# A streaming encoder layer on eight cores: next tile's x on GpSimd's queue, block-wise squares, projections in two pairs of banks, small products kept apart when late

## The diff under test

Four things change. The x of the next tile is issued from GpSimd's program instead of SyncE's (once all weights are cast), and the square of each of its four blocks is a step of its own, planned 10 us behind its load. The projections use banks 0, 1 and 2, 3 in turn, where they used banks 0 and 1. In the plan, a step of a stream may not follow the last one of the same stream sooner than the `room` of that one; only `ws`, `wt` and `cv` have more room (1.65 to 4.95 us) than their TensorE time and 0.3. The step `yd` gets a token TensorE time and so is no longer taken at once. While GpSimd doesn't yet do the roots, VectorE makes the four of a tile in one go.

```diff
 def norm_steps(tl, gi, before):
-    yield Step("elem" if gi else "sq0", tl, gi, needs=[before(0)])
     if gi == 0:
-        yield Step("elem", tl, gi)
+        for b in range(tl.nb):
+            yield Step("sq0", tl, b, needs=[(("load", b), 10.0)])
+    yield Step("elem", tl, gi, needs=[before(0)])
...
-    yield from norm_steps(tl, 0, lambda b: (("load", b), 16.0))
+    yield from norm_steps(tl, 0, lambda b: (("sq0", b), 4.5))
...
         elif nm == "ss":
             pe = 0.2
+        elif nm == "yd":
+            pe = 0.01
...
         elif nm == "proj":
             self.slab(st, ("w_in", a), ("pj", k, a, 1))
             for i2 in range(2):
+                bk = 2 * (a % 2) + i2
                 if a < 2:
-                    self.bank(st, i2, ("u32", k, 2 * a + i2))
+                    self.bank(st, bk, ("u32", k, 2 * a + i2))
...
                 else:
                     m = 2 * (a - 6) + i2
-                    self.bank(st, i2, ("gt", k, m))
+                    self.bank(st, bk, ("gt", k, m))
...
+    apart = [0.0, 0.0]
...
     def ready(s):
         st = seqs[s][at[s]]
-        r = 0.0
+        r = apart[s]
         for (nm, arg), lat in st.needs:
             r = max(r, when.get((s, st.tile.t, nm, arg), 0.0) + lat)
         return r
...
         now += st.pe
+        apart[s] = now + st.room - st.pe - 0.3
...
 # ScalarE
                 if nm == "sq0":
-                    for b in range(nb):
-                        w.wait_ge(*done(("x", k, b)))
-                        square(tl, 0, b, k, ac)
+                    w.wait_ge(*done(("x", k, a)))
+                    square(tl, 0, a, k, ac)
...
+        def x_next(e, w, tl, k, b, sem):
+            if tl.nxt is not None:
+                w.wait_ge(*done(("fin", k, b)))
+                x_in(e, w, tl.nxt, [b] if tl.nb > 1 else range(4), sem)
...
 # GpSimd
+                if nm == "out" and gp:
+                    x_next(e, w, tl, k, a, "xg")
                 if nm == "out" and (gp or tl.kind != "p"):
                     y_out(e, w, tl, k, a)
...
                 if nm == "sq0":
-                    for b in range(tl.nb):
-                        rms_scale(e, w, po, tl, 0, b, k)
+                    rms_scale(e, w, po, tl, 0, a, k)
...
 # SyncE
                 elif nm == "out":
...
-                    if tl.nxt is not None:
-                        w.wait_ge(*done(("fin", k, a)))
-                        x_in(e, w, tl.nxt, [a] if tl.nb > 1 else range(4))
+                    if not st.pool:
+                        x_next(e, w, tl, k, a, "x")
```

More of the change, by code:

```diff
@@ L326, in add @@
             for i2 in range(2):
+                bk = 2 * (a % 2) + i2
                 if a < 2:
-                    self.bank(st, i2, ("u32", k, 2 * a + i2))
+                    self.bank(st, bk, ("u32", k, 2 * a + i2))
                 elif a < 4:
-                    self.bank(st, i2, ("ta", k, 2 * (a - 2) + i2))
+                    self.bank(st, bk, ("ta", k, 2 * (a - 2) + i2))
                 elif a < 6:
                     c = 2 * (a - 4) + i2
-                    self.bank(st, i2, ("vst" if tl.last else "vb", k, c))
+                    self.bank(st, bk, ("vst" if tl.last else "vb", k, c))
                 else:
                     m = 2 * (a - 6) + i2
-                    self.bank(st, i2, ("gt", k, m))
+                    self.bank(st, bk, ("gt", k, m))
         elif nm == "pre":
@@ L585, in build_program @@
         Gfin = sb("Gfin", [128, 1024])
-        mhalf = sb("mhalf", [128, 1]); nwt = sb("nwt", [128, 2])
+        mhalf = sb("mhalf", [128, 1]); nwt = sb("nwt", [128, 8])
         junk = sb("junk", [128, 1024], BF16)
@@ L689, in rms_scale @@
             s, tb = tl.s, tl.tb
-            w.wait_ge(*done(("sq", k, gi, b)))
             if sem.startswith("dve"):
+                bs = [b] if isinstance(b, int) else list(b)
+                b, n_ = bs[0], len(bs)
+                for b_ in bs:
+                    w.wait_ge(*done(("sq", k, gi, b_)))
                 if mk.count.get("dve_nw", 0):
@@ L695, in rms_scale @@
                 n = mk.count["dve_nw"]
-                e.tensor_scalar(nwt[:tb, 0:1], SQ[s][:tb, b:b + 1], 1.0 / D, EPS, ALU.mult, ALU.add).then_inc(*up(sem, ("rs0", k, gi, b)))
+                e.tensor_scalar(nwt[:tb, 0:n_], SQ[s][:tb, b:b + n_], 1.0 / D, EPS, ALU.mult, ALU.add).then_inc(*up(sem, ("rs0", k, gi, b)))
                 w.wait_ge(*done(("rs0", k, gi, b)))
-                newton(e, w, sem, RS[s][:tb, b:b + 1], nwt[:tb, 0:1], nwt[:tb, 1:2], ("rs", k, gi, b), ("rsn", k, gi, b))
+                newton(e, w, sem, RS[s][:tb, b:b + n_], nwt[:tb, 0:n_], nwt[:tb, 4:4 + n_], ("rs", k, gi, b), ("rsn", k, gi, b))
                 mk.at[("nw", n)] = mk.at[("rs", k, gi, b)]
+                for b_ in bs[1:]:
+                    mk.at[("rs", k, gi, b_)] = mk.at[("rs", k, gi, b)]
             else:
+                w.wait_ge(*done(("sq", k, gi, b)))
                 r = RS[s][:tb, b:b + 1]
@@ L1116, in vector_program @@
                 if nm == "sq0" and gv:
-                    for b in range(nb):
-                        rms_scale(e, w, dv, tl, 0, b, k)
+                    if a == nb - 1:
+                        rms_scale(e, w, dv, tl, 0, range(nb), k)
                 elif nm == "tpose":
@@ L1441, in scalar_program, with x_in @@
                     e.activation(FT[s][:32, f1, 0:128], ps[st.banks[1][0]][:32, 0:128], AF.Copy).then_inc(*up(ac, ("sts", k)))
+        def x_in(e, w, tl, blocks, sem):
+            s, k = tl.s, (tl.s, tl.t)
+            if tl.kind == "p":
+                src = dr["xp"][tl.sq, tl.ti * TP:(tl.ti + 1) * TP, :].rearrange("(n b h) d -> h b n d", b=4, h=2)
+                for b in blocks:
+                    for h in range(2):
+                        e.dma_start(out=X[s][h * 64:(h + 1) * 64, b, :], in_=src[h, b]).then_inc(*up(f"{sem}{s}_{b}", ("x", k, b), 16))
+            elif 0 in blocks:
+                src = dr["xs"].rearrange("(n s) d -> s n d", s=8)
+                for i in range(8):
+                    e.dma_start(out=X[s][2 * i:2 * i + 2, 0, :], in_=src[i], allow_slow_non_contiguous=True).then_inc(*up(f"{sem}{s}_0", ("x", k, 0), 16))
+        def x_next(e, w, tl, k, b, sem):
+            if tl.nxt is not None:
+                w.wait_ge(*done(("fin", k, b)))
+                x_in(e, w, tl.nxt, [b] if tl.nb > 1 else range(4), sem)
         def y_out(e, w, tl, k, b):
@@ L1567, in gpsimd_program @@
                     mix_add(e, w, po, tl, k, a, st.fts)
[L1569 to L1579, removed]
         def sync_program(e):
@@ L1609, in sync_program @@
                         w.wait_ge(*done(("su_done",)))
-                    x_in(e, w, tl, [a])
+                    x_in(e, w, tl, [a], "x")
                 elif nm == "carry" and tl.kind != "p":
```

## The program it belongs to

```python
D_MODEL = 1024; D_FF = 2816; D_SSM = D_CONV = 512; CONV_WIDTH = 31; SSM_GROUPS = 32; SSM_STATE = 64

def _rmsnorm(x, g):
    xf = x.astype(jnp.float32)
    y = xf * lax.rsqrt(jnp.mean(xf * xf, axis=-1, keepdims=True) + EPS)
    return (y * g.astype(jnp.float32)).astype(x.dtype)

def _swiglu(x, w1, w3, w2):
    return (jax.nn.silu(x @ w1) * (x @ w3)) @ w2

def _mixer(h, p, h0_re, h0_im, conv_buf):
    proj = h @ p['w_in']                       # 1024 -> 3584
    u, conv_a, conv_g, gate_s, gate_c = jnp.split(proj, [...], axis=-1)
    y_ssm, new_re, new_im = _s5(u, p, h0_re, h0_im)      # diagonal complex state-space scan
    z = jax.nn.gelu(y_ssm)
    z = z * jax.nn.sigmoid(z @ p['ssm_glu_w'] + p['ssm_glu_b'])
    br_s = z @ p['ssm_out_w']
    v = conv_a * jax.nn.sigmoid(conv_g)
    ...
    c = c + p['conv_dw_b']                     # c: depthwise causal convolution of v, 31 taps
    c = jax.nn.silu(_layernorm(c, p['conv_ln_g'], p['conv_ln_b']))
    br_c = c @ p['conv_out_w']
    mix = jax.nn.sigmoid(gate_s) * br_s + jax.nn.sigmoid(gate_c) * br_c
    return mix @ p['w_o'], new_re, new_im, new_buf

def _layer(x, p, h0_re, h0_im, conv_buf):
    x = x + FFN_RES * _swiglu(_rmsnorm(x, p['ffn1_norm']), p['ffn1_w1'], p['ffn1_w3'], p['ffn1_w2'])
    m, new_re, new_im, new_buf = _mixer(_rmsnorm(x, p['mix_norm']), p, h0_re, h0_im, conv_buf)
    x = x + m
    x = x + FFN_RES * _swiglu(_rmsnorm(x, p['ffn2_norm']), p['ffn2_w1'], p['ffn2_w3'], p['ffn2_w2'])
    return x, new_re, new_im, new_buf
# y = _rmsnorm(x, final_norm)
```

## Where the time went without the edit

| what | value |
|---|---|
| time, median of 3 (lowest) | 6517.36 us (6505.03) |
| profiled execution, its time / span of the slowest core | 6512.19 us / 6510.2 us |
| spans of the 8 cores | 6484.4 to 6510.2 us |
| granted TensorE clock, mean of a core | 0.917 to 0.920 |
| busy: TensorE, VectorE, ScalarE, GpSimd | 85%, 33%, 25%, 12% |
| first 800 us (weights cast, setup): TensorE busy, clock | 399.47 us, 0.78 |
| 800 to 3200 us: TensorE busy, clock | 2196.67 us, 0.95 |
| 3200 to 3450 us (the sample tile within): busy, clock | 184.52 us, 0.83 |
| 3450 to 6300 us: busy, clock | 2554.85 us, 0.94 |
| chain that ended last: TensorE, DMA, SyncE's queue | 73%, 9%, 5% |
| x of a tile, SyncE's queue, 256 KB, issue to landing | 9.9 us (median of 128) |
| y of a tile, GpSimd's queue, 256 KB, issue to landing | 5.7 us (median of 128) |
| root of a block on GpSimd: its two operations | 249 and 652 ns |
| square of a block on ScalarE | 1056 ns |

### Its profile

The page is one execution under the profiler, slowest core; times in us unless marked ns, Lnnn a source line. Parts: engine busy times, 40 slices in busy tenths (PEclk is TensorE's granted clock), DMA queues, the critical chain, the costliest instruction groups (busy, mean ns, idle before and its releaser), DMA issues.

```text
span 6510.2 us, 92397 instructions; the slowest of 8 cores (6484.4 to 6510.2 us)
## 1 busy us (share of the span) xinstructions
PE 5517.1 (85%) x32165; PEld 2644.9 (41%) x32165; DVE 2143.9 (33%) x3564; ACT 1641.6 (25%) x2652; POOL 806.5 (12%) x1289
## 2 busy tenths in 40 slices
PE   3455698989898998989876789898999989898998
PEld 1122344444444444444433344444444444444443
DVE  5422333333223333333311233333232333333242
ACT  1111223232322223232312132323222232323221
POOL 1210002020101002020201010101110020101011
PEclk8777899999899999999987899998999999998999
DMA  9899665665647475655677766656474755556463
GB/s 135 162 177 188 152 198 165 181 185 168 207 149 223 144 213 161 187 182 168 205 220 189 214 199 169 207 162 213 146 231 141 210 167 180 187 165 211 149 216 125
DMA packets 733296, 1180.20 MB, mean 181 GB/s; under 512 B 355004, under 2 KB 455084, under 8 KB 732849
## 3 DMA queue, kind: packets, MB, share of 16 engines
q1 hardware_dynamic: 631105, 1081.00, 55.0%
q0 software_dynamic: 90656, 91.60, 9.1%
q10 hardware_dynamic: 11088, 1.71, 0.2%
HBM read 1134.06 MB, written 132.79 MB: 195 GB/s over the span
## 4 chain that ended last, share of the span: by engine, by line
PE 73%; DMA 9%; SPq 5%; issue 4%; DVE 4%; ACT 3%; POOL 1%; ACTq 0%; DVEq 0%; POOLq 0%
PE ps L767 48%; PE ps L861 21%; SPq L1586 4%; DMA ring<-scr_wo 3%; DMA ring<-scr_ffn_w 2%; PE ps L843 2%; ACT ft L1341 1%; ACT junk L1334 1%; SPq L1606 1%; PE ps L908 1%; DVE g L970 1%; DVE h L1127 1%; DMA bu<-g 0%; DMA ring<-scr_w_in 0%; PE ps L882 0%
## 5 line engine op out<-in xcount | busy, mean ns | idle before, releaser
L767 PE MATMUL ps<-h,ring 128*128 128x512 bf16 (+1 forms) x16592 | 3600.3, 376 | 313.8 <-DVE g L1135 103.9
L767 PEld LDWEIGHTS ps<-h,ring 128*128 128x128 bf16 x16592 | 1575.5, 100 | 2222.2 <-issue 505.6
L861 PE MATMUL ps<-ring,g 128*128 128x512 bf16 (+1 forms) x6760 | 1534.7, 384 | 55.0 <-DMA ring<-scr_ffn_w 49.2
L1135 DVE TENSOR_TENSOR g<-ft,ps 128x512 bf16<-128x512 f32 (+1 forms) x748 | 490.2, 656 | 2141.4 <-PE ps L767 2073.2
L1369 ACT ACTIVATE ft<-ps 128x512 f32<-128x512 f32 (+1 forms) x748 | 427.3, 572 | 2276.7 <-PE ps L767 2109.0
L861 PEld LDWEIGHTS ps<-ring,g 128*128 128x128 bf16 (+1 forms) x6760 | 656.2, 99 | 835.8 <-issue 101.5
L1334 ACT ACTIVATE junk<-x 128x1024 bf16<-128x1024 f32 (+1 forms) x260 | 274.5, 1056 | 1125.4 <-DVE x L1145 543.5
L702 POOL TENSOR_SCALAR rs<-ss 128x1 f32<-128x1 f32 (+1 forms) x240 | 59.6, 249 | 2512.4 <-ACT junk L1334 2509.4
L843 PE MATMUL ps<-identb,ft 128*128 128x128 bf16 (+1 forms) x1560 | 143.8, 251 | 252.7 <-ACT ft L1341 221.1
L1127 DVE TENSOR_TENSOR h<-ps,vcols 128x1024 bf16<-128x1024 bf16 (+1 forms) x195 | 229.2, 1205 | 357.6 <-PE ps L843 356.6
L1145 DVE SCALAR_TENSOR_TENSOR x<-ps,x 128x512 f32<-128x512 f32 (+1 forms) x260 | 164.7, 683 | 528.3 <-PE ps L861 524.7
(11 more groups left out here) (189 smaller groups left out, 2837.7 us busy)
## 6 DMA issues: line engine op xcount, KB each, us to landing
ring<-scr_ffn_w SPq DMA_DIRECT2D x1088, 512.0 KB, 4.7
ring<-scr_w_in SPq DMA_DIRECT2D x238, 512.0 KB, 5.3
ring<-scr_cv SPq DMA_DIRECT2D x136, 512.0 KB, 6.6
ring<-scr_wt SPq DMA_DIRECT2D x68, 512.0 KB, 5.9
ring<-scr_w_o SPq DMA_DIRECT2D x68, 512.0 KB, 5.4
x<-xp SPq DMA_DIRECT2D x128, 256.0 KB, 9.9
scr_ffn_w<-ffn_w POOLq DMA_DIRECT2D x64, 512.0 KB, 40.6
yp<-g POOLq DMA_DIRECT2D x128, 256.0 KB, 5.7
```

Source lines behind the costliest of these rows:

```text
L767: i = e.matmul(out, lhsT=wsl[:, cols(k_)], rhs=rhs(k_), start=k_ == 0, stop=k_ == n - 1)
L861: x_ = e.matmul(bk[:tb, :], lhsT=gch(s, kc, T)[:, b * tb:(b + 1) * tb], rhs=wl[:, c * 512:(c + 1) * 512], start=kc == 0, stop=kc == nk - 1)
L1135: e.tensor_tensor(gch(s, i, T), FT[s][:, st.fts[0][0], :T], ps[st.banks[1][0]][:, :T], ALU.mult).then_inc(*up(dv, ("g", k, f, i)))
```

## Expected

The prediction took TensorE, busy about nine tenths of the time between setup and end, to bound the kernel; closing gaps worth 105, 55 and 35 us, in sum 195 us, led to 6320 us, range 6215 to 6450.

## On the chip

Run time went up by 6.4%.

The changed kernel took 6998.53 us (median of 4 executions, 6889.53 to 7236.05) against 6512.76 us of the kernel before: a ratio of 1.0642, 95% interval 1.050 to 1.078.

What follows compares the result with a forecast made beforehand.

Steps and rivals of the forecast that it cites:

- the clock, lower behind gaps: TensorE's clock over the kernel: closing gaps may return a little more time, no size given; gaps that move take about as much back.
- Spacing the small products: TensorE's `wt` product waiting for its second weight slab: keeping late small products apart takes two thirds off 160.7 us, 105 us.
- x from GpSimd's queue and squares block by block: Transposes waiting for ScalarE's scaled copy, 161.9 us, partly at a tile's head: loading and squaring this way takes perhaps 35%, 55 us.
- The contrary case that the prediction named: GpSimd delays about 16 tile heads by 10 us each, spacing only lengthens the mixer's chain: 6,650 us; slower by over 2%, 0.05.
- Four banks for the projections: Gates waiting for ScalarE to empty two banks, 56.5 us: four banks and no squares in front take 60%, 35 us.
- The sum of 195 us: Total predicted gain between setup and end: 105 us from `wt` waits, 55 us from transposes, 35 us from gates.

## Looking back

### Why the prediction was wrong

It said 6320 us, 3% faster, with 5% for slower; measured was a median of 6998.53 us, and by the ratio 6.4% slower.

**The main cause is the granted clock of TensorE, not the schedule.** In the profiled execution every core was held to 0.81 of full speed (the cap) for some 4,000 us or more. TensorE's busy time for the same matmuls was 6113.3 us there; in a later execution of the same kernel without that clock it was 5464.3 us, and the core ended at 6418.4 instead of 6964.5 us. The kernel before has it too: 11 of its 22 executions were slowed, 9 of 16 of the changed kernel, but in the first comparison the lot fell on all four of the changed kernel and one of four of the other. Run again beside each other on two chips, and compared in executions without it, the changed kernel took 0.982 and 0.980 of the time before (0.979 to 0.985 and 0.973 to 0.987, so whether it is over 2% faster stays open), and its 6389 to 6424 us there lie in the predicted range. That the first four all had the cap was in part bad luck. With the norm gains multiplied by zero, so that the activations that enter the large matmuls are zero, and all instructions kept, the cap was absent in 9 of 9. The Trainium skill (TensorE: Matmul & The Clock Gate, the note on the peak-current limiter) describes a limit of 13/16 of the clock that zeroed operands don't trip; the level (0.81) and the zeroed runs agree, its statement that a die is held as long as dense matmuls last doesn't: see the last section.

**The step that failed for the outcome** was to count gaps alone, with the clock, lower behind gaps, as something that "may return a little more". It took the clock as something that only gaps lower. In executions without the cap that came true: the cores' mean clock, 0.917 to 0.920 before, was 0.928 to 0.931 and TensorE's busy time fell from 5517.1 to 5464.3 us, 53 us of the gain. But the level of 0.81 is a third one, read with TensorE busy 50.00 of 50 us, and it cost some eight per cent (6964.5 against 6418.4 us) where it lasted that long; the prediction put it at nothing. The times of the kernel before held the sign: one of its three executions took 7276.82 us against 6505.03. A range from 6215 to 6450 us left out what had happened in one execution of three.

**Three terms of the sum, for executions without the cap:**

- *Spacing the small products, 105 us of the wait for the second `wt` slab.* Right in mechanism and too small: without the spacing the cores took 146 us more, and that wait was 208.2 us over the whole run against 34.7 us; of the 146 us, 43 were busy time at a lower clock. (The wait before was 5.7 us a time on average, 160.7 us over 28, where the prediction says typically 6.5.)
- *x from GpSimd's queue and squares block by block, 55 us gained.* Wrong in sign: with the issue and the squares as before, the cores without the cap were 116 us faster. The prediction counted what the head of a tile gains and not what stands beside it in the same in-order programs. The squares came to stand between the other stream's layernorm blocks, whose scaling is GpSimd's and whose silu is ScalarE's; ScalarE waited 142.2 us for GpSimd, before 1.2 us, and the gap ahead of a tile's first transposes grew from 7.52 to 17.18 us, with this part undone 9.64. With x on SyncE's queue alone 43 us came back, most of it in the gates, and the gap stayed at 16.12 us: the order of the squares makes most of it. The contrary case that the prediction named, about 10 us more at each tile's head because of GpSimd, is what happened, though only 1 us of it came with the issues; the spacing more than paid for it. The 116 us hold beside the spacing: without it the gap at the head was 11.4 to 13.4 us.
- *Four banks for the projections, 35 us.* Not run by itself. TensorE's wait for the gates was 56.5 us in the steady stretches of before, 14.0 us in the whole run with spacing, four banks and x as before, 15.3 us with only the issues back on SyncE's queue, and 46.0 us in the changed kernel. So the issues on GpSimd put most of it back; whether the banks or the spacing had taken it off is not shown (with four banks and no spacing it was 65.5 us).

The sum of 195 us compares with some 110 to 120 us in executions without the cap (6414 to 6424 us against 6527 to 6551 on one chip, 6389 to 6401 against 6506 to 6515 on the other): right in sign and too large. The x term accounts for more than the excess: 146 us gained less 116 us lost leaves 30 us. The other 80 to 90 us no run explains; they belong to what was not run alone (the banks, `yd`, VectorE's roots) or to parts that change each other's worth. The latter plays a part: TensorE waited 221.1 us for the copies ahead of the transposes in the kernel before, 229.3 us with everything changed but the spacing, and 329.1 us with the spacing too, so the block-wise squares cost little there until the spacing came.

### What to carry to other kernels

When both kernels do the same matmuls, compare TensorE's busy time and the granted clock core by core before any wait: 596 us more of busy time at an unchanged count points to the clock; taking the spacing out, a change in the order of the work alone, moved busy time by 43 us. An execution of the kernel before that lies 12% above the lowest belongs in the range of any forecast for a kernel that keeps all eight cores' TensorE full. And a step that two in-order engines pass to each other is better not planned between the steps of another chain that passes between the same two: here each handover then waited for the other chain's.

### What the runs showed of the hardware that was not expected

- The cap goes by pairs of cores. In the profiled execution after, cores 0, 1, 6 and 7 had it from the start to some 4300 to 4550 us and then ran without it for nearly all of the rest; cores 2, 3, 4 and 5 ran without it at first and had it from some 2600 to 2850 us on. In the run with the x part undone cores 4 and 5 had it until about 4750 us, 6 and 7 from about 2300 us on, and 0 to 3 never. The statement of the Trainium skill (TensorE: Matmul & The Clock Gate, the note on the peak-current limiter) that a whole die is held isn't what these traces show.
- It sets in and ends while the load goes on. In windows of 50 us, core 5 of the kernel after read 1.00 from 2550 to 2600 us, then 0.90 and 0.81, with TensorE busy 50.00 of 50 us in each of these two; core 0 read 0.81, then 0.89 from 4300 to 4350 us, then 1.00.
- It is absent in 22 of 56 executions with the true data, of kernels that all keep TensorE busy about nine tenths of the time between setup and end, and in all nine with zeroed activations. What sets it off in one execution and not in the next stays open.
